# A hybrid decoder layer on 8 cores: K's scaling and V's splits first in each step, a new order of the prologue's end, and the pooled sums spread over steps

### What does this kernel compute?

```python
def reference(x, ...):                         # x: (1, 2048, 1024) float32, one layer
    h = rmsnorm(x, norm1_g)
    a_in, qkv, p_in = split(h @ w_in)          # 512 | 3 x 512 | 256 columns
    y_a = chunked_sgu(a_in, ...)               # u * (tril(W) v + b), chunks of 128
    y_b = stick_breaking_attention(q, k, v)    # 8 heads x 64, causal
    y_c = causal_pool_mixer(p_in, ...)         # trailing means, windows 2/4/8/16, minus the token
    y = per_head_rmsnorm(concat(y_a, y_b, y_c))
    x = x + y @ w_o
    return rmsnorm(x + conv_gated_ffn(rmsnorm(x, norm2_g), ...), final_g)

def _stick_breaking_block(q, k, v, q_start):
    z = q @ k.T * 64 ** -0.5
    log_1m = where(mask, log_sigmoid(-z), 0)
    tail = reversed_cumsum(log_1m) - log_1m
    return where(mask, exp(log_sigmoid(z) + tail), 0) @ v
```

### What was edited?

The change touches the order of instructions only; the operations and their tiles stay. At the prologue's end, SyncE issues the loads of x for tile 6 ahead of the moves of K; ScalarE copies the broadcast norm of tile 7 (`keep_rms`) after all K weights, after the rounding and squares of the previous block's x (`X_PREV`) and after two V weights, and rounds both K jobs between the V weights; VectorE splits four K weights before it folds the squares of tile 7; GpSimd subtracts all of `X_PREV` before the K jobs; TensorE sums the squares of tile 7 after four of the eight k chunks of the first K projections, and those of `X_PREV` after the first half of job 2. In the loop, `scale_k` and `low_v` stand first in VectorE's step and `high_v` first in ScalarE's (`high_k` stays behind the sigmoids). The seven sums of the pooling windows, all in step 0, are spread over steps 0, 1 and 2, and the division and subtraction go from step 1 to step 3.

```diff
--- before.py
+++ after.py
@@ -635,12 +635,12 @@
                 load_w(W_V + 2 * half + 1)
             load_w(W_V + 4)
             load_w(W_V + 5)
+            load_x(NT - 2, 0)
+            load_x(NT - 2, 1)
             move_k(0)
             load_w(W_V + 6)
+            move_k(1)
             load_w(W_V + 7)
-            load_x(NT - 2, 0)
-            load_x(NT - 2, 1)
-            move_k(1)
             load_x(NT - 2, 2)
             load_x(NT - 2, 3)
             load_tokens(NT - 2, 0)
@@ -825,14 +825,15 @@
                 (two(window[hi, 1]), own_cols(sum8[hi], 0), own_cols(sum8[hi], 8)),
             ]
 
-            def add_windows():
-                for n, (out, a, b) in enumerate(window_steps):
+            def add_windows(steps):
+                for n in steps:
+                    out, a, b = window_steps[n]
                     if n:
                         pool.wait_ge(window_step, n)
                     else:
                         pool.wait_ge(taken, 2)
                     pool.tensor_tensor(out, a, b, ALU.add).then_inc(window_step, 1)
-                pool.wait_ge(window_step, len(window_steps))
+                pool.wait_ge(window_step, steps.stop)
 
             def subtract_token():
 
@@ -864,17 +865,17 @@
             for q in range(XQ):
                 low_x(NT - 1, q)
             inverse_rms(NT - 1)
-            low_x(X_PREV, 0)
-            low_x(X_PREV, 1)
+            for q in range(XQ):
+                low_x(X_PREV, q)
             low_k(0)
-            low_x(X_PREV, 2)
-            low_x(X_PREV, 3)
+            low_k(1)
             inverse_rms(X_PREV)
-            low_k(1)
-            for q in range(XQ):
-                low_x(NT - 2, q)
+            low_x(NT - 2, 0)
+            low_x(NT - 2, 1)
             bring_carry(0)
             bring_carry(1)
+            low_x(NT - 2, 2)
+            low_x(NT - 2, 3)
 
             for n in range(NU + AV_LAG):
                 J = job_before(n)
@@ -891,10 +892,14 @@
                     inverse_rms(X)
                 if n == 0:
                     inverse_rms(NT - 2)
-                    add_windows()
-                if n == 1:
+                    add_windows(range(0, 3))
+                if n == 2:
+                    pool.wait_ge(pow_done, place_of(NT - 3) + 1)
+                    add_windows(range(5, 7))
+                if n == 3:
                     subtract_token()
                 if n == 1:
+                    add_windows(range(3, 5))
                     pool.wait_ge(v_mean, 1)
                     pool.tensor_tensor(m["v_stat"][:, 2], m["v_stat"][:, 1], m["minus_half"][:, 0:16], ALU.pow).then_inc(v_pow, 1)
                 if n == FIRST[1] + 3:
@@ -1075,18 +1080,23 @@
             high_q(1)
             for w in range(W_K, W_K + 4):
                 high_w(w)
-            keep_rms(NT - 1)
             for w in range(W_K + 4, W_V):
                 high_w(w)
             for q in range(XQ):
                 high_x(X_PREV, q)
                 square_x(X_PREV, q)
+            high_w(W_V)
+            high_w(W_V + 1)
+            keep_rms(NT - 1)
+            high_w(W_V + 2)
             high_k(0)
-            for w in range(W_V, W_END):
+            high_w(W_V + 3)
+            high_w(W_V + 4)
+            high_k(1)
+            for w in range(W_V + 5, W_END):
                 high_w(w)
             high_x(NT - 2, 0)
             high_x(NT - 2, 1)
-            high_k(1)
             high_x(NT - 2, 2)
             high_x(NT - 2, 3)
             high_v(2)
@@ -1128,17 +1138,16 @@
                 act.activation(m["y_hi"][:, c], m["y_t"][:, c], ACT.Copy, scale=m["g_mix"][:, c:c + 1]).then_inc(y_high, 1)
 
             for n in range(NU + AV_LAG):
+                J = job_before(n)
+                if J is not None and v_job(J):
+                    high_v(J)
                 if n < NU:
                     gates(n)
                 X, s = x_step(n)
                 if n == 2:
                     keep_rms(NT - 2)
-                J = job_before(n)
-                if J is not None:
-                    if k_job(J):
-                        high_k(J)
-                    else:
-                        high_v(J)
+                if J is not None and k_job(J):
+                    high_k(J)
                 step = last_step(n)
                 if step in (9, 10):
                     copy_b(step - 9)
@@ -1430,17 +1439,17 @@
             low_w(W_CTX + 3)
             low_q(0)
             low_q(1)
+            take("u", 1)
+            for w in range(W_K, W_K + 4):
+                low_w(w)
             fold_squares(NT - 1)
-            take("u", 1)
-            low_w(W_K)
-            low_w(W_K + 1)
+            take("v", 0)
+            low_w(W_K + 4)
+            low_w(W_K + 5)
             mean_rms(NT - 1)
-            low_w(W_K + 2)
+            low_w(W_K + 6)
             spread_rms(NT - 1)
-            low_w(W_K + 3)
-            take("v", 0)
-            for w in range(W_K + 4, W_V):
-                low_w(w)
+            low_w(W_K + 7)
             dve.wait_ge(const_ready, 5)
             dve.wait_ge(const_zero, 3)
             for half in range(2):
@@ -1456,16 +1465,16 @@
                 src = m["q_t"][:, :, a].rearrange("p h (b t) -> p h b t", b=NBLK)[:, :, :, 0:HALO]
                 dve.tensor_copy(dst, src.bitcast(F32)).then_inc(q_halo_ready, 1)
             mark_queries(NT - 1)
+            low_w(W_V)
             scale_k(0)
+            low_w(W_V + 1)
+            scale_k(1)
+            low_w(W_V + 2)
+            low_w(W_V + 3)
             fold_squares(X_PREV)
-            for w in range(W_V, W_V + 4):
+            for w in range(W_V + 4, W_END):
                 low_w(w)
             mean_rms(X_PREV)
-            low_w(W_V + 4)
-            low_w(W_V + 5)
-            scale_k(1)
-            low_w(W_V + 6)
-            low_w(W_V + 7)
             take("v", 1)
             low_v(2)
 
@@ -1539,18 +1548,18 @@
                 if n == 1:
                     spread_rms(NT - 2)
                 sums = sums_of(n - AV_LAG) if n >= AV_LAG else []
+                J = job_before(n)
+                if J is not None:
+                    if k_job(J):
+                        scale_k(J)
+                    else:
+                        low_v(J)
                 if sums:
                     add_y(sums[0])
                 if n < NU:
                     scan(n)
                     if n == LAST[T] and T:
                         mark_queries(T - 1)
-                J = job_before(n)
-                if J is not None:
-                    if k_job(J):
-                        scale_k(J)
-                    else:
-                        low_v(J)
                 if TURN_LAG <= n < NU + TURN_LAG:
                     low_att(n - TURN_LAG)
                 if len(sums) > 1:
@@ -1878,8 +1887,6 @@
                     pe.wait_ge(w_split, W_CTX + k // 2 + 1)
                     if j:
                         pe.wait_ge(xlo_done, 2 * XQ + k // KQ + 1)
-                    elif k == 5:
-                        sum_x(NT - 1)
                     for b in range(2):
                         mm = split_products(pe, out[:, b * 256:(b + 1) * 256], [(*v_tokens(2 * j + b, k), m["wc_hi"][:, k], m["wc_lo"][:, k])],
                                             first=k == b == 0, last=k == KD - 1 and b == 1)
@@ -1902,14 +1909,15 @@
                         if k == KD - 1 and j % 2:
                             mm.then_inc(job_done, 1)
 
-            project_first(range(0, 3), range(0, 4))
+            project_first(range(0, 4), range(0, 4))
+            sum_x(NT - 1)
+            project_first(range(4, KD), range(0, 2))
+            project_first(range(4, 6), range(2, 4))
             turn_rms(NT - 1)
-            project_first(range(3, 4), range(0, 4))
-            project_first(range(4, KD), range(0, 2))
-            project_first(range(4, KD), range(2, 4))
-            sum_x(X_PREV)
+            project_first(range(6, KD), range(2, 4))
             project_context(1)
             project(2, 0)
+            sum_x(X_PREV)
             project(2, 1)
 
             def pool_products():
```

### Where does the old version spend its time?

How to read it: one execution, slowest core, us unless ns; L and a number is a source line. 1 busy time by engine, 2 the same in 40 slices (tenths; PEclk the granted TensorE clock), 3 DMA queues, 4 the chain that set the end, 5 groups by cost and what they waited for, 6 DMA issues and landing times.

```text
span 629.2 us, 11203 instructions; the slowest of 8 cores (620.0 to 629.2 us)
## 1 busy us (share of the span) xinstructions
PE 570.7 (91%) x4164; PEld 538.1 (86%) x4164; DVE 378.5 (60%) x656; ACT 315.8 (50%) x594; POOL 316.9 (50%) x339
## 2 busy tenths in 40 slices
PE   6969378879898989989999899998999999999995
PEld 5969377759797978979899787898999999999995
DVE  3875713355546465875665688686666776664442
ACT  5673417334334444545634466453767566634440
POOL 4522324953527262654735356764698889800000
PEclk9998799879899998999999899899999999999997
DMA  7866643341514243342402232375477656315601
GB/s 179 229 178 181 178 116 122 93 117 51 151 52 114 75 98 99 72 103 58 93 15 59 43 135 68 101 269 168 142 253 230 207 191 202 126 48 188 196 31 68
DMA packets 37191, 80.22 MB, mean 127 GB/s; under 512 B 6800, under 2 KB 15376, under 8 KB 37008
## 3 DMA queue, kind: packets, MB, share of 16 engines
q1 hardware_dynamic: 37136, 79.49, 43.2%
HBM read 68.45 MB, written 1.05 MB: 110 GB/s over the span
## 4 chain that ended last, share of the span: by engine, by line
PE 39%; issue 22%; POOL 19%; DMA 7%; DVE 5%; ACT 5%; SPq 2%; POOLq 0%; DVEq 0%; ACTq 0%
POOL gate L807 8%; PE turned L207 6%; PE turned L208 6%; PE turned L209 6%; POOL x_lo L759 4%; PE proj L207 3%; PE proj L208 3%; PE proj L209 3%; PE z L207 3%; PE z L208 2%; PE z L209 2%; DMA w_raw<-in_w_first 2%; PE z L1801 1%; DMA x_raw<-in_x_tiles 1%; SPq L606 1%
## 5 line engine op out<-in xcount | busy, mean ns | idle before, releaser
L929 POOL TENSOR_TENSOR up_lo<-up_raw,up_hi 128x1024 fp32r<-128x1024 f32 x28 | 68.3, 2449 | 20.6 <-ACT up_hi L1190 20.4
L207 PE MATMUL proj<-x_hi,wk_hi 128*128 128x256 f32 x256 | 75.0, 293 | 1.9 <-DVE v_t L1321 1.5
L1030 ACT ACTIVATE gate<-z 128x512 f32<-128x512 f32 (+1 forms) x56 | 31.6, 563 | 84.8 <-PE z L1795 52.9
L208 PE MATMUL proj<-x_lo,wk_hi 128*128 128x256 f32 x256 | 73.2, 286 | 0.0
L209 PE MATMUL proj<-x_hi,wk_lo 128*128 128x256 f32 x256 | 73.2, 286 | 0.0
L803 POOL COPY carry<-keep 128x2 f32<-128x2 f32 (+1 forms) x56 | 12.5, 223 | 100.9 <-DVE keep L1352 51.1
L807 POOL TENSOR_TENSOR gate<-keep,gate 128x512 f32<-128x512 f32 (+1 forms) x56 | 63.0, 1125 | 0.0
L759 POOL TENSOR_TENSOR x_lo<-x_raw,x_hi 128x512 fp32r<-128x512 f32 x36 | 47.3, 1320 | 24.3 <-ACT x_hi L978 24.3
L1352 DVE TENSOR_TENSOR_SCAN keep<-z,keep,here 128x256 f32<-128x256 f32 x64 | 46.0, 739 | 14.3 <-ACT z L1031 14.2
L207 PE MATMUL proj<-wv_hi,x_hi 128*128 128x512 f32 x128 | 53.1, 415 | 0.0
L207 PEld LDWEIGHTS proj<-x_hi,wk_hi 128*128 128x128 f32 x256 | 49.9, 195 | 2.6 <-DVE v_t L1321 1.7
(11 more groups left out here) (302 smaller groups left out, 1916.7 us busy)
## 6 DMA issues: line engine op xcount, KB each, us to landing
up_raw<-in_w_up SPq DMA_DIRECT2D x30, 512.0 KB, 4.6
wd_raw<-in_w_down SPq DMA_DIRECT2D x16, 704.0 KB, 5.9
w_raw<-in_w_first SPq DMA_DIRECT2D x36, 256.0 KB, 5.3
x_raw<-in_x_tiles SPq DMA_DIRECT2D x32, 256.0 KB, 2.9
k_t<-k_tmp SPq DMA_DIRECT2D x64, 128.0 KB, 2.4
x_tok<-in_x_tokens SPq DMA_DIRECT2D x14, 512.0 KB, 4.0
up_raw_more<-in_w_up SPq DMA_DIRECT2D x14, 512.0 KB, 4.7
wo_raw<-in_w_o SPq DMA_DIRECT2D x8, 512.0 KB, 3.6
```

Of the source, the lines that this page charges most:

```text
L207: pe.matmul(out, sh, mh, start=first and i == 0, stop=False)
L208: pe.matmul(out, sh, ml, start=False, stop=False)
L929: pool.tensor_tensor(m["up_lo"][:, i % 4], up_raw(i).rearrange("p (k f) -> p k f", k=KD), m["up_hi"][:, i % 4].bitcast(F32), ALU.subtract) ...
L1030: act.activation(m["gate"][0:r, n % RING, 0:w], zz, ACT.Sigmoid).then_inc(gate_done, 1)
```

### How fast was the old version?

| | |
|---|---|
| time, median of 3 runs | 632.07 us (628.57 to 653.87) |
| time of the profiled execution | 630.9 us |
| span of its slowest core (core 3) | 629.2 us |
| spans of the 8 cores | 620.0 to 629.2 us |
| TensorE (PE) busy | 570.7 us, 91% |
| VectorE (DVE) busy | 378.5 us, 60% |
| GpSimd (POOL) busy | 316.9 us, 50% |
| ScalarE (ACT) busy | 315.8 us, 50% |
| mean granted TensorE clock of core 3 | 0.954 |

### What happened to the run time?

Faster: a run takes 3.0% less time than it did.

The changed kernel took 611.93 us (609.39 to 612.57) beside 631.51 us for the kernel before. The ratio is 0.970, with a 95% interval of 0.965 to 0.975: faster by 19.6 us. Against 630.94 us the gain is 19.0 us. The forecast was 615 us, in a range of 604 to 627.

What follows compares the result with a forecast made beforehand. TensorE was busy 91% of the span, so only its waits could pay. The terms 6 + 4 + 7 = 17 us came off 632.07 us, giving 615 us, with a range of 604 to 627 us.

Steps and rivals of the forecast that it cites:

- prologue, up to the first halo gate: Prologue's end: TensorE's waits for folded squares, 4.2 and 9.7 us, are filled with K and V products; 6 us gained.
- first tile: First steps: spreading GpSimd's seven window sums shortens waits for weighed gates and the first K move; about 4 us.
- six later tiles: Each later tile's end: K's scaling first starts the K chain about 2 us earlier; 1.2 us off each, 7 us.
- the load of the last V weight behind the K moves: Prologue: it arrives as late as before; with the K chain tied to sigmoids, 629 us; chance of within 2%, 0.34.

### Why the prediction came out at the right size, with its parts mis-sized

The main cause of the gain is the place of K's scaling in VectorE's step. With that one move alone on the kernel before, the time fell from 632.07 to 616.5 us (ratio 0.974); with it alone taken out of the changed kernel, the time rose from 611.93 to 626.68 us. The whole change brought 19.6 us.

The forecast was 615 us from three terms that added up to 17 us. The measured time, 611.93 us, lies 3 us below, within the range of 604 to 627. That the sum came out near is luck: one term was far too small and one too large.

| term | predicted | measured, mean of 8 cores |
|---|---|---|
| prologue, up to the first halo gate | 6 us | 1.2 us (98.2 to 97.0) |
| first tile | 4 us | 3.2 us (34.9 to 31.7) |
| six later tiles | 7 us | 15.1 us (218.1 to 203.0) |

**The later tiles: the mechanism was right, the term was mis-sized by half.** The prediction said that K's scaling stood behind a scan and that the chain from it to the next tile's halo scores would start about 2 us sooner. It started 2.14 us sooner, measured from the sigmoid of the same step. But the prediction then took only 1.2 us a tile, on the reason that ScalarE's rounding would hold the chain. It didn't: after, the scaling ended at 154.44 + 0.69 = 155.13 us and the rounding began at 155.16, because the two sigmoids ahead of it (0.60 us each from 154.02) were just done. All of the 2 us came through. TensorE's waits for the move of K in the six tiles fell from 12.3 to 1.0 us in the mean of the eight cores, 11.3 us where 7 had been counted.

The rest was not in the sum at all: TensorE's clock. In one tile's end before, TensorE waited 2.54 us and then ran its 16 halo matmuls in 3.56 us at a granted clock of 0.57, mostly at 1.2 GHz; after, with a wait of 0.32 us, the same 16 took 2.07 us at 1.00, 2.4 GHz. That tile took 35.4 us on its core, the next one, in which the clock did not fall, 33.2 us, the third, in which it fell again, 34.6 us, and after such tiles take 31.0 to 32.2 us on all cores. So the wait cost about 2.1 us a tile, and a fall of the clock 1.4 to 2.2 us more where it came. Over the six, TensorE was busy for 205.5 us before and 201.7 after, in the mean of the cores, with the same matmuls: 3.8 us. With K's scaling alone moved it was 201.9 us, and with it alone put back into the changed kernel 205.9, so the clock goes with the wait. The Trainium skill, "TensorE: Matmul & The Clock Gate", section "Part 1: The HAM clock gate (the "warmup" mystery)", says that a gate passes either half or all of the pulses of a 2.4 GHz clock, depending on how busy TensorE has been of late. The trace agrees: 1.00, then 0.57 behind the idle time, then 1.00 again, though a wait of the same length brought no fall in the next tile.

**The first tile: size right.** GpSimd subtracted the first K job 18.6 us behind the first gate, since all seven pooling sums, the division and a power of 2.92 us stood ahead of it. With the sums spread alone the distance was 14.7 us, the first tile 31.1 us instead of 34.9, and the time 627.36 us instead of 632.07. The prediction expected the wait for weighed gates and the wait for K's move to shrink. In the mean of the eight cores the first did, from 3.2 to 1.8 us, and the second grew from 4.2 to 5.2: the whole chain up to the next tile had moved forward, wait included.

**The prologue: the step that failed.** The prediction counted 6 of the 13.9 us of waits for folded squares as won. The new prologue alone took 630.33 us beside 632.07, and its first gate came 0.5 us sooner; over the four kernels with the new prologue and the four with the old one that were profiled, the gate came 1.1 us sooner in the mean, which is no more than their scatter. Two things took the gain back.

The first is that the removed waits came back on TensorE: 11.3 us for squares before, in the mean of the eight cores, and 12.0 us for split weights after. The trace points to VectorE's own order. The second K scaling needs `k_tmp` empty, so it waits for the first K job's move; the change put it ahead of six V weight splits (before, only two stood behind it). On all eight cores VectorE stood idle there for 5.9 to 6.0 us, and TensorE waited for the splits behind it. The Trainium skill, "TensorE: Matmul & The Clock Gate", section "Architectural detail: the array is 16× 32×32, not 1× 128×128", says that VectorE takes its queue strictly in order. The trace agrees: on core 4 the high halves of the next V weights were rounded by 69.9 us, and their splits, which needed nothing from K, started at 75.24, behind the scaling at 74.64.

The second is that the first gate did not hang on those waits alone. On every core of all eight kernels profiled it came 7.0 us behind ScalarE's rounding of V, which stood behind the last loads of x for tile 6 (the tile after the first). Before, those loads stood behind the second K job's move, issued at 83.3 us in the mean. After, the move is issued at 75.1 us, but the loads wait until GpSimd has subtracted the first two quarters of that x, GpSimd waits for the mean of the previous block's squares, and that mean stands behind all V weight splits in VectorE's list: it came at 82.4 us in the mean, where it had come at 73.5 before. Ahead of that, the first K scaling stands behind a V weight whose high half comes after the previous block's x on ScalarE: it started at 64.6 us in the mean, where it had started at 61.7 before.

The prediction had named one danger here, the load of the last V weight behind the K moves, and it was real but small: VectorE waited 2.1 to 2.3 us for that weight on every core. With the two last weights issued ahead of the moves, the path from the second K scaling to the first gate took 22.7 us instead of 25.1, but the first gate came at 96.6 us, hardly sooner than 97.0, and the time was 609.52 us, no difference clear of the intervals. A kernel with the two scalings or the mean of squares further forward or back was not tried, so apart from that weight this account is read from the traces, not shown by a run.

**V's splits.** The prediction gave them no term and no reason for that; with them alone moved first the kernel took 631.53 us beside 632.07, so none was due.

The stages add up. The first gate gained 0.5 us in the kernel with the new prologue alone, the first tile 3.8 us with the sums spread alone, the six tiles 14.8 with K's scaling alone: 19.1 us, against 19.5 us of the whole change in the mean span.

### What carries over to other kernels?

Where several engines pass a result along a chain that ends in a DMA, ask what stands ahead of its first link in that engine's list, not only how long the links are: here a scan of 1.4 us ahead of K's scaling cost 2.5 us per tile, clock included. Price a removed wait of TensorE with its clock, by comparing the same matmuls behind a wait and without one. And when a wait is removed, look for the next thing in the same list that waits: a scaling moved ahead of work that was ready stood 5.9 us for its buffer, with that work behind it. Follow the path to the point that you want sooner, too: by the traces, a mean moved behind a batch of splits held the loads that the first gate needed.

### What was not expected of the hardware?

- Much the same wait ahead of the halo scores brought the clock down in some tiles and not in others of the same run. On core 3 before, the waits were 2.54, 2.37 and 2.38 us, and the halo matmuls behind them had a median of 415 ns at 168.4 us, 281 ns at 203.1 us and 415 ns at 236.3 us. That is why its tiles of equal work took 35.4, 33.2 and 34.6 us in turn.
- GpSimd's power on 128x16 elements took 2.92 us, where the subtraction of 128x512 took 1.28 us. A small statistic can be the longest piece in a list.
- Within one run the cores reached the first halo gate between 93.6 and 100.1 us (after), though all run the same list. A change of a few microseconds in the prologue can be read only from the mean of the cores, or from a stretch between two operations of one core: from the second K scaling to the first gate the eight cores lay within 1.8 us.
